# A hybrid encoder step with a PEER layer on one core: store of rel_line in pieces, u and wq loads over all partitions, 32 more frames by fetched rows

## The chip, the cores and the metric

The kernel runs on one NeuronCore of a Trainium2 chip. The metric is device time in microseconds (us) for one execution of the whole program. The time before is the median of 3 runs. One further execution was profiled, and all rows below come from it.

## The reference, cut to what matters

One layer of a streaming encoder handles 512 prompt frames and 32 sample frames, 1024 channels each. First come an input projection, chunk-band attention with a relative-position bias, an mLSTM memory, and a merge. Then comes the PEER layer, in which every frame picks 16 experts for each of 8 heads (128 picks) out of 16384 single-neuron experts:

```python
q = (xb @ wq).reshape(nb, PEER_HEADS, 2, PEER_DKEY // 2)
s = jnp.einsum('nhpd,hpkd->nhpk', q, sub_keys)
sv, si = lax.top_k(s, PEER_TOPK)
...
fv, fi = lax.top_k(cand, PEER_TOPK)
eidx = jnp.take_along_axis(cidx, fi, axis=-1)
g = jax.nn.softmax(fv, axis=-1)
u = expert_u[eidx]
vv = expert_v[eidx]
act = jax.nn.gelu(jnp.einsum('nhkd,nd->nhk', u, xb), approximate=False)
return jnp.einsum('nhk,nhkd->nd', (g * act), vv)
```

All arithmetic is float32. `expert_u` and `expert_v` are tables of 16384 rows of 1024 floats (64 MB each).

## The kernel before, in words

The program is a row of blocks, each with one hand-written instruction list per engine: SP (SyncE) issues nearly all DMAs, POOL (GpSimd) the indirect ones, and semaphores tie the lists together. DMAs issued by SP go into one queue, q1, in program order. POOL's indirect DMAs go into q0.

**project.** Weight tiles of 128 columns (512 KB) are loaded by `load_tile(i)` into `w_raw`, which has two slots, split into a high and a low part by POOL (`split(i)`, L470 and L472), and multiplied by PE (L363, 48 matmuls of 272 columns for a pair of high and low parts and a tile of queries or keys). `load_tile(i)` waits until tile i-2 is split. After tile 5 SP also stores `rel_line`: 8 partitions of `work`, one per head, 768 floats each, written 128 times over into a DRAM table of 8 x 128 rows (3 MB). The attention reads it back much later, skewed. The weight loads behind it are in the same queue.

**queries.** `peer_wq` is loaded in two halves (`w[0]`, `w[1]`, 2 MB each) and split by ACT (`split_weights`) and POOL; ACT's first split stands in its list between the evictions `xn_high` of the normalised frames, so the wait for the first half holds them too. The first three blocks of `u` are loaded here as well.

**search, the u stage.** A loop over 128 blocks of 128 experts. `hidden.load(n)` brings block n (128 rows of `peer_u`, 512 KB) into one of `USLOTS` = 3 slots of `u_nat` by four DMAs; DVE transposes it in 32 x 32 squares (L1291) and subtracts the high part (`uT_low`, L1303), ACT makes the high part (L1298), and PE multiplies the block with all dense frames (L1311): 8 x 3 matmuls of N columns. ACT applies gelu, and SP stores the result (`hidden`). Because of the square transposes, a partition group a (of 32) must hold quarter a of the channels of all rows. `load(n+3)` waits for the transpose of block n. Beside this DVE sorts the scores and picks the experts in steps that `Plan` spreads over the blocks; POOL, ACT and PE turn the picks of each dense frame into a routing matrix, four frames to a batch, which SP stores in groups of 16 frames. The frames that are not dense are handled by fetched rows: POOL gathers 128 rows of `peer_u`, one to a partition (L1229), and DVE forms 128 dot products (L1239), through a ring of RING = 3 row buffers. `ALL` = 96 gathers do the sample frames (32 of them) and the last 64 prompt frames (64 of them, two sets of picks side by side).

**experts, the v stage.** The same again with `peer_v`: 128 blocks of one 512 KB load each, 24 matmuls of N columns (L1888), ACT and DVE splitting `v` and the weighted hidden values (L1834, L1859, L1861), and per eight blocks two loads of 1792 KB of `hidden` and `routing`. The 96 gathers are repeated on `peer_v`, and DVE adds them up (`gathered.add`, L1261). **finish** sums both ways and normalises.

Of the kernel before, what the change touches and what calls it, by code (L numbers as in the profile page):

```python
# [14 lines left out]
P = 128  # L15
# [18 lines left out]
FETCHED = P // 2  # L34
SETS = P // FETCHED
HALVED = P - FETCHED
# [14 lines left out]
LATE = 2  # L51
AHEAD_LOADS = 64 if HALVED else 48
MORE = PH * TOPK // SETS
ALL = PICKS + MORE
# [36 lines left out]
def program(nc, x_prompt, x_sample, cache_att_k, cache_att_v, state_mlstm_C, state_mlstm_n, state_mlstm_m,  # L91
# [4 lines left out]
    with ExitStack() as whole:  # L96
# [13 lines left out]
        k.same = keep("same_frame", [P, TS + FETCHED])  # L110
# [25 lines left out]
        k.area0, k.area2 = area[0][:, :], area[2][:, :]  # L136
# [19 lines left out]
        with ExitStack() as last:  # L156
            hold = holder(last)
            gathered.acc = hold("gathered_acc", [P, 2, D])
# [58 lines left out]
def project(nc, k, hold, x_prompt, x_sample, cache_att_k, cache_att_v, state_mlstm_C, state_mlstm_n,  # L217
# [165 lines left out]
    with nc.Block() as block:  # L383
        @block.sync
        def _(sp):
# [44 lines left out]
            sp.wait_ge(line_stored, 16)  # L430
# [188 lines left out]
        def _(dve):  # L619
# [85 lines left out]
            dve.wait_ge(line_stored, 16)  # L705
# [500 lines left out]
class Gathered:  # L1206
# [3 lines left out]
    def __init__(self, nc, k, keep, peer_u, peer_v):  # L1210
        self.nc, self.k, self.peer_u, self.peer_v = nc, k, peer_u, peer_v
        self.rows = keep("gathered_rows", [P, RING, D])
        self.x = keep("gathered_x", [P, 2, D])
# [8 lines left out]
    def fetch(self, pool, m):  # L1222

        pool.wait_ge(self.index_ready, 1)
        if m % ALL >= PICKS:
            pool.wait_ge(self.more_ready, 32 * SETS)
# [4 lines left out]
                                          ).then_inc(self.fetched[m % RING], 16)  # L1231

# [3 lines left out]
    def dot(self, dve, m):  # L1236
        self.arrived(dve, m)
        row = self.rows[:, m % RING, :]
        self.nc.vector.scalar_tensor_tensor(out=row, in0=row, scalar=1.0, in1=self.x[:, 0 if m < PICKS else 1, :], op0=ALU.mult, op1=ALU.mult,  # L1239
# [6 lines left out]
    def weigh(self, dve):  # L1246
        dve.wait_ge(self.weight_ready, 1)
        dve.wait_ge(self.more_ready, 32 * SETS)
# [3 lines left out]
    def add(self, dve, m):  # L1252
# [3 lines left out]
        acc = self.acc[:, 0 if m < PICKS else 1, :]  # L1256
        if m in (0, PICKS):
# [7 lines left out]
class Hidden:  # L1265
# [60 lines left out]
def queries(nc, k, hold, hidden, gathered, norm2_g, peer_wq, peer_sub_keys):  # L1326
# [16 lines left out]
    with nc.Block() as block:  # L1343
# [8 lines left out]
        def _(sp):  # L1352
# [15 lines left out]
            sp.wait_ge(row_scaled, 2)  # L1368
            for g in range(SETS - 1):
# [602 lines left out]
```

## Time and profile before

| what | value |
|---|---|
| time before, median of 3 runs | 2185.53 us (2179.06 to 2189.41) |
| the profiled execution's own time | 2187.16 us |
| its span, first to last instruction | 2185.4 us |
| TensorE clock granted, mean | 0.961 of full speed |
| PE busy (matmul) | 2011.7 us, 92% of the span |
| DVE, ACT, POOL busy | 59%, 42%, 36% |
| u stage, first to last matmul | 749.4 to 1509.9 us |
| v stage, first to last matmul | 1523.0 to 2165.1 us |

Busy time of PE has to be read with care, since matmuls are pipelined: one lasts 0.36 us in the trace where the next starts 0.20 us after it. The distance between starts is the price of one. The share of the DMA engines is a mean over 16 of them: a share of 0.5 may mean sixteen engines half of the time, or eight of them all of the time.

### The profile page before, as it was taken

The numbers are of one execution on the slowest core, as the hardware profiler recorded it, in microseconds if no ns is written. First come the engines' busy times: TensorE is split into PE (matmuls) and PEld (weight loads), VectorE is DVE, ScalarE is ACT, GpSimd is POOL, SyncE is SP. The second block draws the span as 40 slices with busy tenths as digits, with TensorE's granted clock in tenths as the row PEclk, the third lists the DMA queues.
The fourth block names the chain that finished last, engine by engine and source line by source line (L and its number), as shares of the span: only waits on it lengthen the run. The fifth ranks groups of instructions, "written<-read, shape, count | busy, mean of one in ns | idle before, by whom it ended". The sixth has DMA issues, their size and how long they took to land. (4 is left out here: it accounts for less than half of the span.)

```text
span 2185.4 us, 32122 instructions
## 1 busy us (share of the span) xinstructions
PE 2011.7 (92%) x11629; PEld 1826.0 (84%) x11629; DVE 1282.9 (59%) x2482; ACT 918.6 (42%) x2008; POOL 797.6 (36%) x780
## 2 busy tenths in 40 slices
PE   7299987998996999999999999996999999999997
PEld 6298876886895998898999999996989889998896
DVE  2014352334613299999999855552566666666666
ACT  4012112224314233585888888882333323323333
POOL 4142322322321201485898888880011111111110
PEclk9699988999997999999999999998999999999999
DMA  6431135222606166788889899988679879889873
GB/s 150 71 87 39 39 127 91 81 77 89 210 20 137 41 178 184 203 256 239 254 233 264 247 265 265 259 255 271 221 253 293 284 252 298 284 273 298 269 252 108
DMA packets 304465, 421.70 MB, mean 193 GB/s; under 512 B 32116, under 2 KB 248692, under 8 KB 300724
## 3 DMA queue, kind: packets, MB, share of 16 engines
q1 hardware_dynamic: 276660, 318.98, 50.4%
q0 software_dynamic: 27648, 100.68, 15.0%
q8 instruction: 93, 1.52, 0.3%
q14 instruction: 64, 0.52, 0.1%
HBM read 346.43 MB, written 72.42 MB: 192 GB/s over the span
## 5 line engine op out<-in xcount | busy, mean ns | idle before, releaser
L1311 PE MATMUL ps<-x_high,uT_high 128*128 128x448 f32 x1024 | 383.9, 375 | 15.8 <-DVE uT_low L1303 15.8
L1888 PE MATMUL ps<-hid_high,v_high 128*128 128x448 f32 x1024 | 376.9, 368 | 22.8 <-DVE hid_low L1861 22.8
L1555 POOL TENSOR_SCALAR area<-iota_row,chosen 128x128 f32<-128x128 f32 x448 | 376.5, 854 | 2.6
L1888 PE MATMUL ps<-hid_low,v_high 128*128 128x448 f32 x1024 | 375.7, 367 | 0.0
L1888 PE MATMUL ps<-hid_high,v_low 128*128 128x448 f32 x1024 | 375.7, 367 | 0.0
L1311 PE MATMUL ps<-x_high,uT_low 128*128 128x448 f32 x1024 | 375.3, 367 | 0.0
L1311 PE MATMUL ps<-x_low,uT_high 128*128 128x448 f32 x1024 | 374.9, 366 | 0.0
L1834 ACT CAST v_high<-area 128x1024 fp32r<-128x1024 f32 x128 | 134.2, 1048 | 448.2 <-PE ps L1888 369.7
L1229 POOL DMA_INDIRECT gathered_rows<-in_peer_v_dram,gathered_index x96 | 96.8, 1009 | 570.1 <-DVE gathered_acc L1261 481.5
L1859 DVE TENSOR_TENSOR v_low<-area,v_high 128x1024 fp32r<-128x1024 f32 x128 | 156.8, 1225 | 233.7 <-ACT v_high L1834 233.7
L1303 DVE TENSOR_TENSOR uT_low<-u_turned,uT_high 128x1024 fp32r<-128x1024 f32 x128 | 159.3, 1244 | 158.8 <-ACT uT_high L1298 158.8
L1888 PEld LDWEIGHTS ps<-hid_high,v_high 128*128 128x128 f32 x1024 | 192.6, 188 | 44.0 <-DVE v_low L1859 25.8
L1311 PEld LDWEIGHTS ps<-x_high,uT_high 128*128 128x128 f32 x1024 | 194.0, 189 | 34.5 <-DVE uT_low L1303 20.0
L363 PE MATMUL ps<-xnT_high,w_high 128*128 128x272 f32 x576 | 176.3, 306 | 42.1 <-POOL w_low L472 41.0
L1888 PEld LDWEIGHTS ps<-hid_low,v_high 128*128 128x128 f32 x1024 | 192.7, 188 | 17.1
L1888 PEld LDWEIGHTS ps<-hid_high,v_low 128*128 128x128 f32 x1024 | 192.6, 188 | 17.2
L1311 PEld LDWEIGHTS ps<-x_high,uT_low 128*128 128x128 f32 x1024 | 193.4, 189 | 14.8
L1311 PEld LDWEIGHTS ps<-x_low,uT_high 128*128 128x128 f32 x1024 | 194.1, 190 | 13.7
L1229 POOL DMA_INDIRECT gathered_rows<-in_peer_u_dram,gathered_index x96 | 108.2, 1128 | 251.3 <-DVE gathered_rows L1239 176.0
L1291 DVE STREAM_TRANSPOSE u_turned<-u_nat 128x1024 uint32<-128x1024 uint32 x128 | 158.7, 1240 | 29.0 <-DMA u_nat<-in_peer_u_dram 27.8
L363 PE MATMUL ps<-xnT_high,w_low 128*128 128x272 f32 x576 | 169.1, 294 | 0.0
L363 PE MATMUL ps<-xnT_low,w_high 128*128 128x272 f32 x576 | 168.9, 293 | 0.0
(289 smaller groups left out, 3731.5 us busy)
## 6 DMA issues: line engine op xcount, KB each, us to landing
u_nat<-in_peer_u_dram SPq DMA_DIRECT2D x512, 128.0 KB, 4.7
area<-in_peer_v_dram SPq DMA_DIRECT2D x128, 512.0 KB, 5.3
hidden<-gelu_out SPq DMA_DIRECT2D x128, 224.0 KB, 3.3
routing<-dense SPq DMA_DIRECT2D x28, 1024.0 KB, 6.1
w_raw<-in_w_in_dram SPq DMA_DIRECT2D x44, 512.0 KB, 4.0
area<-hidden SPq DMA_DIRECT2D x8, 1792.0 KB, 8.6
gelu_in<-hidden SPq DMA_DIRECT2D x8, 1792.0 KB, 9.5
routing_in<-routing SPq DMA_DIRECT2D x8, 1792.0 KB, 16.7
```

Source lines behind the costliest of these rows:

```text
L363: ins = nc.tensor.matmul(pe_out, a(kk), b(kk), start=(kk == 0 and p == 0), stop=(kk == KD - 1 and p == 2))
L1229: self.nc.gpsimd.indirect_dma_start(self.rows[:, m % RING, :], None, table[0], bass.IndirectOffsetOnAxis(ap=self.index[:, m % ALL:m % ALL ...
L1291: self.nc.vector.transpose(self.u_turned[:, n % 2, :, :].bitcast(U32).rearrange("p b (g i) -> p g b i", i=BLK), self.u_nat[:, n % USLOTS, ...
L1303: self.nc.vector.tensor_tensor(self.low[:, n % 2], self.u_turned[:, n % 2], self.high[:, n % 2], ALU.subtract).then_inc(self.low_done, 1)
L1311: ins = self.nc.tensor.matmul(self.k.ps[:, b, 0:N], w[:, b, kk, :], x[:, kk, 0:N], start=(kk == 0 and p == 0), stop=(kk == KD - 1 and p == 2))
L1555: ins = nc.gpsimd.tensor_scalar(first[:, b % AREAS, f, :], iota[:, :], chosen[:, 0, c:c + 1], None, ALU.is_equal)
L1834: nc.scalar.copy(v_high[:, n % 2, :], v_nat[:, n % V, :]).then_inc(v_high_done, 1)
L1859: nc.vector.tensor_tensor(v_low[:, n % 2, :], v_nat[:, n % V, :], v_high[:, n % 2, :], ALU.subtract).then_inc(v_low_done, 1)
L1888: ins = nc.tensor.matmul(ps[:, kk, 0:N], v[:, b, kk * P:(kk + 1) * P], h[:, b, :], start=(n == 0 and p == 0), stop=(n == P - 1 and p == 2))
```

## The change

Three edits go together. (1) `MORE` is now a list of two groups of fetched prompt frames, frames 64 to 127 of the last prompt tile as before and frames 32 to 63 beside them in four sets of 32 partitions. `HALVED` goes from 64 to 32, N from 448 to 416 columns, the gathers `ALL` from 96 to 128 in each stage, the routing batches from 112 to 104; the copies that spread indices and weights go from 4 DMAs to 12. In the v stage the adds are spread evenly over the blocks. (2) The store of `rel_line` is cut into `PIECES` = 8 of 16 rows per head, one behind each of tiles 5 to 12. (3) Each of the four DMAs of a u block now takes 32 whole rows of `peer_u` and writes all 128 partitions, where it took a quarter of the channels of 128 rows and wrote 32 partitions; the loads of `peer_wq` change in the same way, from 4 DMAs a half to 8.

```diff
-FETCHED = P // 2
-SETS = P // FETCHED
-HALVED = P - FETCHED
+MORE = [(P - 96, 32), (P - 64, 64)]
+HALVED = min(lo for lo, _ in MORE)
...
+PIECES = 8
...
+SETS = [P // f for _, f in MORE]
+TAKEN = [PH * TOPK // n for n in SETS]
+FROM = [PICKS + sum(TAKEN[:j]) for j in range(len(MORE) + 1)]
+ALL = FROM[-1]
...
-                if i == 5:
-
-
+                if 5 <= i < 5 + PIECES:
                     sp.wait_ge(line_done, 1)
-                    sp.dma_start(k.line_dram, bcast(line, 1, P)).then_inc(line_stored, 16)
+                    rows = slice((i - 5) * P // PIECES, (i - 4) * P // PIECES)
+                    sp.dma_start(k.line_dram[:, rows], bcast(line, 1, P // PIECES)).then_inc(line_stored, 16)
...
-        for a in range(QUARTERS):
-            sp.dma_start(self.u_nat[a * BLK:(a + 1) * BLK, v, :].rearrange("i (g d) -> i g d", g=P // BLK),
-                         self.peer_u[0, n * P:(n + 1) * P, a * D // QUARTERS:(a + 1) * D // QUARTERS].rearrange("(g i) d -> i g d", i=BLK)
+        for g in range(QUARTERS):
+            rows = n * P + g * BLK
+            sp.dma_start(self.u_nat[:, v, g * 256:(g + 1) * 256], self.peer_u[0, rows:rows + BLK, :].rearrange("i (a d) -> a i d", a=QUARTERS)
                          ).then_inc(self.u_loaded[v], 16)
...
-                for a in range(QUARTERS):
-                    sp.dma_start(w[c][a * BLK:(a + 1) * BLK, :, :],
-                                 peer_wq[0, a * D // QUARTERS:(a + 1) * D // QUARTERS, c * 512:(c + 1) * 512].rearrange("(b j) n -> j b n", j=BLK)
+                for b in range(KD):
+                    sp.dma_start(w[c][:, b, :], peer_wq[0].rearrange("(a b j) n -> a b j n", a=QUARTERS, j=BLK)[:, b, :, c * 512:(c + 1) * 512]
                                  ).then_inc(wq_loaded[c], 16)
...
-                if n >= 8 and n % 5 != 0 and (n - 8) * 4 // 5 < ALL:
+                while added[0] < min(ALL, (n - 6) * ALL / (P - 14)):
                     gathered.add(dve, added[0])
                     added[0] += 1
```

**SP in project.** The store of `rel_line` (source `work`) among the loads of weight tiles; the shape is that of the destination. Before:

```order
L399 DMA w_raw<-in_w_in_dram 128x8x128 x4
L418 DMA rel_line<-work 1024x1x768
L399 DMA w_raw<-in_w_in_dram 128x8x128 x22
L420 DMA out_dram<-x 128x4x512
L421 DMA out_dram<-x 32x512
```

Of the change:

```order
L402 DMA w_raw<-in_w_in_dram 128x8x128 x4
L420 DMA rel_line<-work 8x16x768
L402 DMA w_raw<-in_w_in_dram 128x8x128
L420 DMA rel_line<-work 8x16x768
L402 DMA w_raw<-in_w_in_dram 128x8x128
```

One store ahead of 22 tile loads has become eight, each with one tile load behind it.

**SP in queries and at the start of search.** The loads of `peer_wq` into `area0` and `area2` (printed as `area`), and of the first u blocks. Before:

```order
L1357 DMA g_row<-in_norm_g_dram 128x1024
L1360 DMA area<-in_peer_wq_dram 32x8x512 x8
L1284 DMA u_nat<-in_peer_u_dram 32x4x256 x12
L1367 DMA gathered_x<-gathered_x 32x1024 x3
L1370 DMA gathered_x<-gathered_x 64x1024
```

Of the change:

```order
L1364 DMA g_row<-in_norm_g_dram 128x1024
L1367 DMA area<-in_peer_wq_dram 128x1x512 x16
L1292 DMA u_nat<-in_peer_u_dram 128x1x256 x12
L1373 DMA gathered_x<-gathered_x 32x1024 x3
L1380 DMA gathered_x<-gathered_x 32x1024 x3
L1380 DMA gathered_x<-gathered_x 64x1024
```

The destination of a u DMA is 128 partitions of one run of 256 floats where it was 32 partitions of four. The source, which is not printed, is `i (a d) -> a i d` in the diff: 4 quarters outermost, then 32 rows, where it was 32 rows outermost, then 4 groups.

**DVE in the u stage, around the picks of the second sort.** L1239 (before) and L1246 (change) are the dot products of a fetched row. Before:

```order
L1683 MAX_INDEX fi<-fv,area 128x8 x8
L1239 SCALAR_TENSOR_TENSOR gathered_rows,gathered_pre<-gathered_rows,gathered_x 128x1024
L1291 STREAM_TRANSPOSE u_turned<-u_nat 128x4x8x32
L1303 TENSOR_TENSOR uT_low<-u_turned,uT_high 128x1024
L1733 TENSOR_TENSOR picked<-fv 128x128
```

Of the change:

```order
L1699 MAX_INDEX fi<-fv,area 128x8 x8
L1246 SCALAR_TENSOR_TENSOR gathered_rows,gathered_pre<-gathered_rows,gathered_x 128x1024 x2
L1298 STREAM_TRANSPOSE u_turned<-u_nat 128x4x8x32
L1310 TENSOR_TENSOR uT_low<-u_turned,uT_high 128x1024
L1749 TENSOR_TENSOR area<-fv 128x128
```

Some blocks now have two dot products where none had more than one.

## Rows read from the trace of the kernel before

**Rows 1.** Windows of the u stage, two parts of it, the v stage.

```profile
core 0: us, PE busy (x) PEld busy (x) DVE busy (x) ACT busy (x) POOL busy (x), PEclk, DMA share, GB/s
749.00:1510.00 761.00, 742.47 (x4125) 688.01 (x4108) 609.38 (x1373) 528.64 (x1295) 487.66 (x547) 0.99 0.83 237
793.00:1231.00 438.00, 424.84 (x2352) 391.30 (x2351) 417.50 (x1096) 297.46 (x712) 263.95 (x294) 1.00 0.82 233
1231.00:1458.00 227.00, 227.00 (x1295) 213.71 (x1294) 136.56 (x150) 187.65 (x501) 200.43 (x227) 1.00 0.91 258
1523.00:2167.00 644.00, 632.49 (x3073) 577.11 (x3074) 406.06 (x480) 192.97 (x256) 93.94 (x93) 1.00 0.81 261
```

**Rows 2.** Sources L1311 and L1888: ns min/median/max, first and last start in us.

```profile
L1311 PE MATMUL ps<-x_high,uT_high x1024: 361/364/740, 749.4 to 1509.9; 128*128 128x448 f32 x171
...
L1888 PE MATMUL ps<-hid_high,v_high x1024: 362/368/712, 1523.0 to 2165.1; 128*128 128x448 f32 x171
```

**Rows 3.** Timeline of PE, 448 columns (54 matmuls) and 272 columns (81 matmuls).

```profile
1700.96 0.36 PE L1888 MATMUL ps<-hid_low,v_high 128*128 128x448 f32 x1
...
1711.70 0.36 PE L1888 MATMUL ps<-hid_high,v_high 128*128 128x448 f32 x1
...
28.40 0.29 PE L363 MATMUL ps<-xnT_high,w_low 128*128 128x272 f32 x1
...
38.46 0.29 PE L363 MATMUL ps<-xnT_low,w_high 128*128 128x272 f32 x1
```

**Rows 4.** Waits of the whole kernel: total us, times, longest.

```profile
PE ps L363 <- POOL w_low L472: 41.0, 1, 41.0
```

**Rows 5.** Timeline of SP's queue, 30 to 260 us.

```profile
36.03 0.82 SPq L418 DMA_DIRECT2D rel_line<-work  x1
43.31 205.69 SPq L399 DMA_DIRECT2D w_raw<-in_w_in_dram  x19
```

**Rows 6.** Tile w_raw, 0 to 240 us: issue to landing.

```profile
DMA to landing us min/median/max: 3.7/3.9/57.9
```

**Rows 7.** Timeline of POOL, splits of weight tiles.

```profile
101.22 1.04 POOL L470 CAST w_high<-w_raw 128x1024 fp32r<-128x1024 f32 x1 [54.50 <-DMA w_raw<-in_w_in_dram]
...
147.61 1.04 POOL L470 CAST w_high<-w_raw 128x1024 fp32r<-128x1024 f32 x1 [7.17 <-PE ps L363]
```

**Rows 8.** Windows of 4 us in project, columns as in rows 1.

```profile
56.00:60.00 4.00, 4.00 (x34) 4.00 (x34) 0.50 (x1) 0.00 (x0) 0.00 (x0) 1.00 0.47 51
60.00:64.00 4.00, 3.79 (x31) 3.57 (x29) 0.68 (x2) 0.00 (x0) 0.00 (x0) 1.00 0.72 113
...
92.00:96.00 4.00, 0.00 (x0) 0.00 (x0) 0.00 (x0) 0.00 (x0) 0.00 (x0) 0.50 0.71 116
...
104.00:108.00 4.00, 3.18 (x14) 3.21 (x15) 0.00 (x0) 0.00 (x0) 3.92 (x3) 0.50 0.47 131
...
136.00:140.00 4.00, 4.00 (x36) 4.00 (x35) 0.85 (x2) 0.00 (x0) 3.92 (x3) 1.00 0.46 125
```

**Rows 9.** Window in merge around one load of w_out, 128 partitions.

```profile
584.00:588.00 4.00, 4.00 (x32) 4.00 (x33) 2.38 (x7) 1.86 (x3) 0.00 (x0) 1.00 0.71 246
```

**Rows 10.** The page: DMA queues, and the issues of u loads.

```profile
q1 hardware_dynamic: 276660, 318.98, 50.4%
q0 software_dynamic: 27648, 100.68, 15.0%
...
u_nat<-in_peer_u_dram SPq DMA_DIRECT2D x512, 128.0 KB, 4.7
```

**Rows 11.** Timeline of ACT in queries.

```profile
684.70 1.04 ACT L1383 CAST wq_high<-area 128x1024 fp32r<-128x1024 f32 x1 [6.89 <-DMA area<-in_peer_wq_dram]
```

**Rows 12.** Windows of 5 us in queries, loads of wq, then of u.

```profile
685.00:690.00 5.00, 1.65 (x8) 1.21 (x8) 3.18 (x12) 5.00 (x16) 2.48 (x2) 0.50 1.07 209
...
695.00:700.00 5.00, 5.00 (x24) 5.00 (x24) 4.44 (x6) 0.00 (x0) 0.00 (x0) 0.51 1.11 239
```

**Rows 13.** Groups of DVE, 793 to 1231 us, and tile gathered_rows in the v stage.

```profile
L1239 DVE SCALAR_TENSOR_TENSOR gathered_rows<-gathered_rows,gathered_x 128x1024 f32<-128x1024 f32 x58 | 74.0, 1275 | 1.9
...
L1261 DVE SCALAR_TENSOR_TENSOR gathered_acc<-gathered_rows,gathered_weight,gathered_acc x94: 1275/1277/1281, 1567.1 to 2159.0; 128x1024 f32<-128x1024 f32 x94
```

More of the change, by code:

```diff
@@ L109, in program @@
         k.ones = keep("ones", [P, P])
-        k.same = keep("same_frame", [P, TS + FETCHED])
+        k.same = keep("same_frame", [P, TS + P - HALVED])
         k.x = keep("x", [P, NT, D])
@@ L1231, in fetch, with part @@
                                           ).then_inc(self.fetched[m % RING], 16)
+    @staticmethod
+    def part(m):
+        return sum(m >= f for f in FROM[:-1])
     def arrived(self, eng, m):
@@ L1238, in dot @@
         row = self.rows[:, m % RING, :]
-        self.nc.vector.scalar_tensor_tensor(out=row, in0=row, scalar=1.0, in1=self.x[:, 0 if m < PICKS else 1, :], op0=ALU.mult, op1=ALU.mult,
+        self.nc.vector.scalar_tensor_tensor(out=row, in0=row, scalar=1.0, in1=self.x[:, self.part(m), :], op0=ALU.mult, op1=ALU.mult,
                                             accum_out=self.pre[:, m:m + 1]).then_inc(self.used, 1)
@@ L1367, in _ @@
                 sp.dma_start(gathered.x[g * TS:(g + 1) * TS, 0, :], gathered.x[0:TS, 0, :]).then_inc(gathered.x_ready, 16)
-            sp.wait_ge(row_scaled, 2)
-            for g in range(SETS - 1):
-                sp.dma_start(gathered.x[g * FETCHED:(g + 1) * FETCHED, 1, :], gathered.x[HALVED:P, 1, :]).then_inc(gathered.x_ready, 16)
-            sp.wait_ge(gathered.x_ready, 16 * (EXTRA - 1 + SETS - 1))
+            sp.wait_ge(row_scaled, 1 + len(MORE))
+            copies = EXTRA - 1
+            for j, (lo, frames) in enumerate(MORE):
+                for g in range(SETS[j]):
+                    if g * frames != lo:
+                        copies += 1
+                        sp.dma_start(gathered.x[g * frames:(g + 1) * frames, 1 + j, :], gathered.x[lo:lo + frames, 1 + j, :]).then_inc(gathered.x_ready, 16)
+            sp.wait_ge(gathered.x_ready, 16 * copies)
         @block.scalar
@@ L1515, in step @@
                     sp.wait_ge(pick_done, 1)
-                    for g in range(SETS):
-                        half, picks = slice(g * FETCHED, (g + 1) * FETCHED), slice(g * MORE, (g + 1) * MORE)
-                        sp.dma_start(gathered.index[half, PICKS:], flat[HALVED:P, picks]).then_inc(gathered.more_ready, 16)
-                        sp.dma_start(gathered.weight[half, PICKS:], picked[HALVED:P, 2, picks]).then_inc(gathered.more_ready, 16)
+                    for j, (lo, frames) in enumerate(MORE):
+                        rows, mine = slice(lo, lo + frames), slice(FROM[j], FROM[j + 1])
+                        for g in range(SETS[j]):
+                            to, picks = slice(g * frames, (g + 1) * frames), slice(g * TAKEN[j], (g + 1) * TAKEN[j])
+                            sp.dma_start(gathered.index[to, mine], flat[rows, picks]).then_inc(gathered.more_ready, 16)
+                            sp.dma_start(gathered.weight[to, mine], picked[rows, 2, picks]).then_inc(gathered.more_ready, 16)
                 for b in plan.routing.get(n - 3, []):
@@ L1920, in _ @@
                 if t == 3:
-                    for c in range(2):
-                        ins = nc.tensor.matmul(ps[HALVED:P, 2 * t + c, :], same[:, TS:], gathered.acc[:, 1, c * 512:(c + 1) * 512], start=True, stop=True)
+                    for j, (lo, frames) in enumerate(MORE):
+                        cols = slice(TS + lo - HALVED, TS + lo - HALVED + frames)
+                        for c in range(2):
+                            ins = nc.tensor.matmul(ps[lo:lo + frames, 2 * t + c, :], same[:, cols], gathered.acc[:, 1 + j, c * 512:(c + 1) * 512],
+                                                   start=True, stop=True)
                 ins.then_inc(turned, 1)
```

39 lines of the change are left out of this document (21 added, 18 removed).

## Prediction

> **What bounds the kernel now.** I read the windows by stage first, then the timelines inside the stages. In the u stage, 761 us long, the reader is to see two engines near their limit and a third resource close behind: PE is busy 742 us, DVE 609 us, and the sixteen DMA engines 0.83 of the time [rows 1]. In its part from 793 to 1231 DVE is busy 417.5 of 438 us (95%); from 1231 to 1458 DVE falls to 60%, PE never stops and the DMA share is 0.91. The v stage is PE alone: 24 matmuls a block start 0.2027 us apart ((1711.70 - 1700.96)/53) [rows 3], so 128 blocks need 623 us of the 642 us between first and last [rows 2], at a DMA share of 0.81 [rows 1]. In project one wait stands out: PE stood 41.0 us for a weight tile [rows 4]. The tile was late because its load, issued at 43.3 behind the store of `rel_line` (36.0), landed 57.9 us later [rows 5, 6], and POOL could split it only at 101.2 [rows 7].
>
> **What the store tells of the DMA engines.** While it runs alone the share is 0.47 and the rate 51 GB/s [rows 8]. At 60 to 64 the rate is 113: (113 - 51) x 4 us is 248 KB, nearly half of a 512 KB tile, and the share rises to 0.72. The same comes again at 92 to 96 (116 GB/s). Half of a tile lands at once, the other half waits for the end of the store. I read this as eight engines full with the store and eight free. The store's source is `work[0:8]` repeated 128 times, so its outermost dimension is 8, while its destination has 1024 rows. An outermost count of 8 on one side alone kept the DMA to 8 engines.
>
> The Trainium skill has this as a rule, in "DMA: Bandwidth & Descriptors", section "Why a DMA increments its semaphore by 16 and not by 1": a DMA takes the largest number of engines, up to 16, that divides the outermost dimension of both of its sides. For the new u loads, sides of 128 and of 4, the page says 4 engines, and always the lowest-numbered ones; for the old, 32 and 32, it says 16. By a mere reading of "over all partitions" they would use all 16 (first rival). The store's share agrees with the page; no row of before shows a DMA with an outermost 4 of this size.
>
> **The change part by part.**
>
> *(1) The u loads: +419 us.* The new source is `a i d`, 4 outermost. Going from the store, each of the 512 u loads and 16 wq loads now runs on 4 engines. That they are always the same four is my assumption (a DMA's own choice would be made anew from the same counts); then a quarter of the engines does all the u work. The rate of one engine: a `w_out` load, 1 KB runs into 128 partitions as the new u loads, shows 246 GB/s at share 0.71, so 246/(16 x 0.71) = 21.7 GB/s [rows 9]. A block is 524 KB, 131 KB per engine, 6.04 us; 125 blocks that are not loaded ahead make 755 us on each of the four. They carry a sixteenth of all the rest as well: 0.83 x 761 = 632 us in the stage now [rows 1], of which u itself is 33 KB per block and engine. That is 1.5 us at 21.7 GB/s, 1.8 at the mean of queue q1 (50.4% of 2185 us for 319 MB) [rows 10], 2.7 at the 12.2 GB/s of rows 12 (209/(16 x 1.07)). I take 2.0, since these loads are slower than the queue's mean but not as crowded as in rows 12; 125 x 2.0 = 250, rest 382 us. More gathers: 192 gathers cost 15.0% of 2185 us, 1.71 us of every engine each [rows 10], 32 of them 55 us. The smaller hidden and routing stores save some 12 us. Sum on the four engines: 755 + 382 + 55 - 12 = 1180 us against 761 now. Nothing hides it: three slots are refilled in order, and a full queue is full all stage long. So +419 us. Bounds: with packets overlapping to a share of 1.11 as in rows 12, 1180/1.11 = 1063, +302; with u at 1.5 us today the rest is 62 larger, +481; with the new loads at 16.4 GB/s, between the 12.2 and 21.7 above, 8.0 us a block, 1425, +664.
>
> *(2) 32 columns fewer: 0 in the u stage.* From 448 to 272 columns the distance falls from 0.2027 to 0.1257 us (10.06/80) [rows 3], 0.44 ns a column, so 32 columns are 14.0 ns, 0.34 us a block and 43 us a stage. In the u stage PE waits for the four DMA engines, about 9.4 us a block, and its gain is idle time. The same covers the 32 added dots: the plan puts 78 instead of 58 of them between blocks 8 and 81, 20 x 1.275 us = 25 us of DVE [rows 13]. If that cover is gone they cost: 417.5 + 25.5 = 443 us of DVE in a stretch that takes 438 now [rows 1].
>
> *(3) The v stage: -15 us.* PE gives 43 us. 32 more adds at 1.277 us are 41 us of DVE [rows 13], 447 of 601 us, covered. The DMA work is 0.81 x 644 = 522 us, plus 55 for gathers, less some 12 for smaller hidden and routing loads: 565 in 601 us, 0.94, and nearly 1 where the gathers stand, without the first and last blocks. The bursts of two big loads per eight blocks then delay `v` loads more than the 19 us of idle that there is now (642 - 623). I take a third of the gain; bounds -43 and 0.
>
> *(4) The store in pieces: -35 us.* The bytes and engines stay: about 61 us (3.1 MB at 51 GB/s [rows 8]), 7.7 us a piece, again 8 engines. Between pieces each tile needs 33 KB per engine at 125/(16 x 0.46) = 17 GB/s [rows 8], 1.9 us. So a tile comes every 9.6 us where PE uses 48 x 0.1257 = 6.0. PE has six tiles ahead, until 63. Going through: tile 6 lands by 49, tile 7 at 58, 8 at 68, then 77, 87, 97; with 3.5 us of splitting PE waits about 9 us in three or four parts and ends tile 11 near 108, where it did so at 147.6 (POOL's wait for PE ends there [rows 7]). That is 40; I take 35, because short waits can bring the half clock that 104 to 108 shows [rows 8]. Bounds -25 and -41, the whole wait [rows 4].
>
> *(5) queries: +14 us.* The first half of wq, 2.1 MB, takes 10 us at the 209 GB/s of rows 12; on four engines it is 524 KB each, 24 us. ACT stood waiting for it at 684.7 [rows 11] with all evictions behind it, PE behind them. The second half and the u blocks are needed 20 us later each; covered. Bounds 0 and +25.
>
> *(6) Small:* 8 more copies of indices, a reduce, two matmuls at the end: 0 to 3 us, taken as 0.
>
> Sum: 2187.2 - 35 + 14 + 419 - 15 = **2570 us**, from the profiled execution's own time (2187.2, span 2185.4), which is within 0.1% of the median shown.
>
> **The rivals.**
>
> *All 16 engines after all (the other side), 0.13.* For it: engines might be dealt out by destination partitions, or each load might take the next four in turn, and the store's half share could come from its source in 8 partitions. Then the loads get faster: the old ones, 32 partitions each, ran at 12.2 GB/s per busy engine [rows 12], the 128-partition load at 21.7 [rows 9]. The Trainium skill ("SBUF — State Buffer", section "Door 1: The DMA port swizzle (why [64,N] ≈ [32,N])") says that 32 partitions reach half of the SBUF ports; rows 12 against rows 9 agree. Time: -35 for the store, -5 in queries (half of 10 us), 0 between 793 and 1231, since DVE needs 443 there, -8 behind it (46 blocks x 0.34 is 15, of which POOL, 200 of 227 us busy [rows 1], gives back half), -15 in v: 2124 us. It decides from the point where a u block takes less than (761 + 36 - 425)/125 = 3.0 us of every engine, 425 being the other work in (1) and 36 the net of the other edits. Against it: half a tile landing twice [rows 8].
>
> *Slower still, 0.05.* Four engines, and each slower because all runs of a quarter go through one engine, or PE at half clock in its idle-filled blocks (24 matmuls of 0.19 x 2 = 9.1 us, and with routing more than the 9.4). At 16.4 GB/s: 2187.2 - 35 + 14 + 664 - 15 = 2815.
>
> *The pieces do nothing, 0.10, inside the forecast's range.* Eight pieces in the same queue leave the same sum of work before tile 13; if pieces and tiles didn't overlap with PE as above, the 35 us are lost: 2605.
>
> *Hidden anyway, 0.02.* Packets from several queues overlap so well that the u stage is no longer: 2187 - 10 or so, no change.
>
> **How the numbers follow.** The forecast, four engines, has 0.80 with the pieces' rival inside, and its range is made of the bounds of (1): low 2570 - 117 - 20 = about 2430, high 2570 + 62 + 50 for the lost store gain and half clocks, and somewhat toward the slow rival, 2760. The first rival (0.13) stays outside, so does most of the slow one. Within 0.5% of before is about what a measurement of this kernel can't tell from no change. Faster by more: 0.13; within: 0.02; slower by more: 0.85.
>
> **What would show it.** In the profile after: the u stage longer than 1050 us, DMA share near 0.5 to 0.6 in it though DVE waits for `u_nat` loads in nearly every block; landing of a u load far above 4.7 us [rows 10]; PE idle about 4 us a block. ACT's wait for wq near 20 us. The store: no 41 us wait, several of 2 to 5. v stage 620 to 640 us with a share above 0.9. Wrong would be: u loads landing in 3 to 5 us at a share of 0.85, then the first rival holds.

## The result

The changed kernel takes **2500.09 us** (median of 4 runs, 2495.38 to 2504.15) against 2184.11 us for the kernel before (4 runs in all): a ratio of 1.1446, 95% interval 1.141 to 1.1481. The forecast was 2570 us with a range of 2430 to 2760. The profiled execution has a span of 2502.3 us, 316.9 longer than before.

The difference is placed by the starts of each stage's first instruction. The norm that opens queries is the first `area<-x` on ACT; it stood at 663.59 before:

```profile
663.59 1.06 ACT L175 ACTIVATE area<-x 128x1024 f32<-128x1024 f32 x1 [27.01 <-PEq L996]
```

The same instruction after, and then ACT's first split of `wq` (timeline of ACT, after; [rows 11] has that of before):

```profile
619.08 1.06 ACT L178 ACTIVATE area<-x 128x1024 f32<-128x1024 f32 x1 [27.01 <-PEq L998]
...
648.98 1.04 ACT L1393 CAST wq_high<-area 128x1024 fp32r<-128x1024 f32 x1 [17.91 <-DMA area<-in_peer_wq_dram]
```

The sources of the two big matmuls after (ns min/median/max, first and last start; [rows 2] before):

```profile
L1318 PE MATMUL ps<-x_high,uT_high x1024: 344/353/716, 713.4 to 1785.4; 128*128 128x416 f32 x171
```

```profile
L1904 PE MATMUL ps<-hid_high,v_high x1024: 344/351/687, 1797.8 to 2480.2; 128*128 128x416 f32 x171
```

| stretch | before | after | difference | forecast |
|---|---|---|---|---|
| start to norm | 663.6 | 619.1 | -44.5 | -35 |
| norm to first u matmul | 85.8 | 94.3 | +8.5 | +14 |
| first u matmul to first v matmul | 773.6 | 1084.4 | +310.8 | +419 |
| first v matmul to end of span | 662.4 | 704.5 | +42.1 | -15 |
| sum | 2185.4 | 2502.3 | +316.9 | +383 |

The windows of the u stage and of the v stage after (columns as in [rows 1]):

```profile
713.00:1786.00 1073.00, 806.38 (x4062) 762.82 (x4044) 641.28 (x1437) 511.26 (x1223) 439.42 (x547) 0.88 0.54 180
1797.80:2481.00 683.20, 612.03 (x3072) 600.00 (x3072) 436.13 (x511) 189.20 (x256) 144.48 (x125) 0.94 0.80 265
```

In the u stage every engine has idle time, and the DMA engines, which seem idle too, went from 0.83 to 0.54 [rows 1]. What the engines waited for is in the list of waits of the whole kernel after (total us, times, longest):

```profile
DVE u_turned L1298 <- DMA u_nat<-in_peer_u_dram: 414.2, 108, 14.8
...
ACT gelu_out L1326 <- DMA hidden<-gelu_out: 342.8, 71, 16.1
...
PE ps L1318 <- DVE uT_low L1310: 265.6, 104, 11.0
...
ACT v_high L1850 <- DMA area<-in_peer_v_dram: 141.8, 23, 11.0
```

The same waits before:

```profile
ACT v_high L1834 <- DMA area<-in_peer_v_dram: 78.4, 14, 7.0
...
DVE u_turned L1291 <- DMA u_nat<-in_peer_u_dram: 27.8, 13, 12.3
...
ACT gelu_out L1319 <- DMA hidden<-gelu_out: 8.2, 1, 8.2
```

DVE stood 108 times for a u block, where it did so 13 times before. PE stood behind DVE. The stores of `hidden` are late as well, though the change did not touch them but for their width: they share q1 with the loads. The last row after belongs to the v stage; this wait was there before and has grown, from 14 to 23 times and from 78.4 to 141.8 us.

The page's DMA queues after ([rows 10] before): q1 moved 8 MB less, but its packets took 38.7% of 2502 us x 16 engines where they took 50.4% of 2185 us. In the mean a packet took less time, and the stage took more.

```profile
q1 hardware_dynamic: 266652, 310.99, 38.7%
q0 software_dynamic: 36864, 134.23, 16.6%
```

### The profile page after: what moved, and what is told of

Same layout as the page of the kernel before. It is cut to its first block and busy times, and to the rows that moved or that the text cites. A ratio compares the mean times of both kernels' runs of the same rounds, so it can differ in the third digit from the quotient of the medians.

```text
span 2502.3 us, 32153 instructions
## 1 busy us (share of the span) xinstructions
PE 2055.4 (82%) x11569; PEld 1924.4 (77%) x11569; DVE 1346.2 (54%) x2580; ACT 897.6 (36%) x1936; POOL 800.3 (32%) x812
## 3 DMA queue, kind: packets, MB, share of 16 engines
q1 hardware_dynamic: 266652, 310.99, 38.7%
## 5 line engine op out<-in xcount | busy, mean ns | idle before, releaser
L1318 PE MATMUL ps<-x_high,uT_high 128*128 128x416 f32 x1024 | 412.7, 403 | 266.0 <-DVE uT_low L1310 265.6
L1904 PE MATMUL ps<-hid_high,v_high 128*128 128x416 f32 x1024 | 373.8, 365 | 82.8 <-DVE hid_low L1877 82.8
L1318 PE MATMUL ps<-x_low,uT_high 128*128 128x416 f32 x1024 | 395.6, 386 | 0.0
L1318 PE MATMUL ps<-x_high,uT_low 128*128 128x416 f32 x1024 | 395.5, 386 | 0.0
L1904 PE MATMUL ps<-hid_low,v_high 128*128 128x416 f32 x1024 | 370.7, 362 | 0.0
L1904 PE MATMUL ps<-hid_high,v_low 128*128 128x416 f32 x1024 | 369.8, 361 | 0.0
L1231 POOL DMA_INDIRECT gathered_rows<-in_peer_v_dram,gathered_index x128 | 147.4, 1151 | 548.2 <-DVE gathered_acc L1268 440.7
L1571 POOL TENSOR_SCALAR area<-iota_row,chosen 128x128 f32<-128x128 f32 x416 | 302.7, 746 | 2.4
L1326 ACT ACTIVATE gelu_out<-ps 128x416 f32<-128x416 f32 x128 | 66.2, 517 | 524.0 <-DMA hidden<-gelu_out 342.8
L1268 DVE SCALAR_TENSOR_TENSOR gathered_acc<-gathered_rows,gathered_weight,gathered_acc 128x1024 f32<-128x1024 f32 x125 | 160.0, 1280 | 22.2 <-DMA gathered_rows<-in_peer_v_dram,gathered_index 20.2
```

The lines of the kernel that those rows point to most:

```text
L1231: self.nc.gpsimd.indirect_dma_start(self.rows[:, m % RING, :], None, table[0], bass.IndirectOffsetOnAxis(ap=self.index[:, m % ALL:m % ALL ...
L1268: ins = self.nc.vector.scalar_tensor_tensor(out=acc, in0=row, scalar=w, in1=acc, op0=ALU.mult, op1=ALU.add)
L1318: ins = self.nc.tensor.matmul(self.k.ps[:, b, 0:N], w[:, b, kk, :], x[:, kk, 0:N], start=(kk == 0 and p == 0), stop=(kk == KD - 1 and p == 2))
L1326: self.nc.scalar.activation(self.out[:, b, :], self.k.ps[:, b, 0:N], ACT.Gelu).then_inc(self.gelu_done, 1)
L1571: ins = nc.gpsimd.tensor_scalar(first[:, b % AREAS, f, :], iota[:, :], chosen[:, 0, c:c + 1], None, ALU.is_equal)
L1904: ins = nc.tensor.matmul(ps[:, kk, 0:N], v[:, b, kk * P:(kk + 1) * P], h[:, b, :], start=(n == 0 and p == 0), stop=(n == P - 1 and p == 2))
```

## The experiments

### The three edits apart

**e1_pieces**: the kernel before with only the store of `rel_line` in pieces.

```diff
-                if i == 5:
+                if 5 <= i < 5 + PIECES:
                     sp.wait_ge(line_done, 1)
-                    sp.dma_start(k.line_dram, bcast(line, 1, P)).then_inc(line_stored, 16)
+                    rows = slice((i - 5) * P // PIECES, (i - 4) * P // PIECES)
+                    sp.dma_start(k.line_dram[:, rows], bcast(line, 1, P // PIECES)).then_inc(line_stored, 16)
```

> The kernel before with the store of rel_line in eight pieces and nothing else. My theory (the pieces give all of what project gained, 44.5 us between the trace's start and the end of merge in the changed kernel): 2184 - 44 = 2140 us, with the splits of tile 8 to 13 every 7.8 us. Rival (the pieces alone give less, part of the gain came with the other edits): 2150 to 2184.

Measured: 2139.15 us, ratio 0.9818 (0.9789 to 0.9848) to the kernel before. The norm of queries starts at 614.45, 49.1 earlier, and POOL splits a tile every 7.9 us, as the theory has it; u and v stage are as before.

**e2_loads**: the kernel before with only the new u and `wq` loads.

```diff
-        for a in range(QUARTERS):
-            sp.dma_start(self.u_nat[a * BLK:(a + 1) * BLK, v, :].rearrange("i (g d) -> i g d", g=P // BLK),
-                         self.peer_u[0, n * P:(n + 1) * P, a * D // QUARTERS:(a + 1) * D // QUARTERS].rearrange("(g i) d -> i g d", i=BLK)
+        for g in range(QUARTERS):
+            rows = n * P + g * BLK
+            sp.dma_start(self.u_nat[:, v, g * 256:(g + 1) * 256], self.peer_u[0, rows:rows + BLK, :].rearrange("i (a d) -> a i d", a=QUARTERS)
```

> The kernel before with the new loads of u and wq and nothing else: 448 columns, 96 gathers, one store. My theory (every one of these loads runs on the same four engines, which are then full): the four engines have 755 us of u and 382 us of other work, at the overlap of 1.1 that the changed kernel showed 1034 us of u stage against 761, and 9 us more in queries: about 2184 + 273 + 9 = 2466 us. Rival (the loss in the u stage needs the 32 added gathers or the DVE work too, not the loads alone): 2190 to 2300.

Measured: 2467.07 us (one run). Window of its u stage:

```profile
756.00:1788.00 1032.00, 820.51 (x4106) 740.37 (x4106) 606.00 (x1373) 537.00 (x1295) 425.76 (x547) 0.92 0.52 175
```

The loads alone make 272 us of u stage, so the rival, that the gathers or DVE's work are needed for the loss, is refuted.

**e3_old_loads**: the changed kernel with the old u and `wq` loads (the diff above the other way round).

> The changed kernel with the old loads of u and wq: pieces, 416 columns and 128 gathers stay. My theory: project -44, queries 0, u stage about as before (DVE has 443 us of work where it had 438 us of time, a few us back in the later blocks: -8), v stage +41 as in the changed kernel since nothing there changes: about 2173 us. Rival (the v stage was slow only because of what the new loads left behind): v stage 600 to 620 us, 2110 to 2130.

Measured: 2188.96 us, ratio 1.0025 (1.0007 to 1.0043). That is 16 us above what was expected: the v stage came as slow as expected, but the u stage did not get 8 us shorter than before, it got 7 longer. Against e1_pieces, what differs is 416 dense columns and 32 more fetched rows in each stage. It costs 50 us. The windows show where:

```profile
703.00:1471.00 768.00, 709.65 (x4051) 685.10 (x4044) 644.76 (x1437) 504.51 (x1223) 523.07 (x547) 0.98 0.88 251
1483.00:2165.00 682.00, 613.39 (x3072) 601.51 (x3072) 436.08 (x512) 188.97 (x256) 145.09 (x125) 0.94 0.80 265
```

The u stage is 8 us longer than in e1_pieces (767.7 against 759.6 between matmuls), the v stage 40 (681.6 against 641.9). So the v stage's loss comes with the columns and the rows, and has nothing to do with the new loads. Which of the two brings it is asked of e7_fewer below.

### What of the u loads is slow

**e5_flat**: the kernel before with DMAs of the same size into all 128 partitions, but with the source's pieces as one dimension of 128.

```diff
+            sp.dma_start(self.u_nat[:, v, g * 256:(g + 1) * 256], self.peer_u[0, rows:rows + BLK, :].rearrange("i (a d) -> (i a) d", a=QUARTERS)
```

> The kernel before with u loads that write all 128 partitions from whole rows as the new ones do, but with a source whose outermost dimension is 128 (quarter and row taken as one dimension), so that rows and quarters stand in other places of the tile: the products of the u stage are of permuted data, the work is the same. My theory (the outermost 4 is what costs): u stage 745 to 761 us, 2170 to 2184 us, u loads landing faster than 4.7 us. Rival (writing 128 partitions from whole rows is what is slow): u stage 1000 us or more, 2450 us.

Measured: 2179.44 us, ratio 0.9995 (0.998 to 1.0011). Its u stage moved the old bytes at the old speed with less time in the engines, a share of 0.74 against 0.83:

```profile
749.00:1510.00 761.00, 740.71 (x4101) 686.30 (x4099) 608.41 (x1373) 528.28 (x1297) 488.19 (x547) 0.99 0.74 239
```

Writing 128 partitions is a small relief of the DMA engines here; a u load took 4.7 us to land in the median, as before, and not less as expected. The loss lies in the order of the dimensions.

**e9_outer8, e10_outer4, e11_outer2**: only the outermost count is varied, at 8, 4 and 2. A DMA has 128 pieces of 1 KB each time, and the pieces inside one outermost step lie side by side in memory.

```diff
+            sp.dma_start(self.u_nat[:, v, g * 256:(g + 1) * 256],
+                         self.peer_u[0, n * P:(n + 1) * P, :].rearrange("(h g i) (a d) -> h g (i a) d", h=8, g=QUARTERS, a=QUARTERS)[:, g]
```

> The kernel before with only its u loads changed: four DMAs a block, each of 128 pieces of 1 KB into 128 partitions, the pieces ordered as 8 outermost by 16 by 256 elements (other rows and quarters land in each partition than the reference wants, so the output differs; bytes, pieces and everything behind them stay). The run with 128 outermost took 2179 us (u stage 757), the run with the change's own loads, 4 outermost, 2467 (u stage 1033). Theory (the outermost count is the number of engines that carry the DMA): eight engines carry 382 + 125 x 3.02 = 760 us in the u stage, below or at what the stage takes anyway with the overlap that the others showed, so u stage 757 to 790, time 2180 to 2215. Rival (only a count that is a multiple of 16 is spread at all, others run at the four engines' pace): like 4 outermost, 2440 to 2470.

> The same with 4 outermost by 32 by 256: the outermost step is now one of 32 rows, and the pieces inside it lie one behind the other in memory, where the change's own loads step over a quarter of the columns. Theory: four engines as in the change's loads, u stage about 1030, time 2184 + 272 = 2456 (2420 to 2480). Rival (what costs is that one outermost step gathers 1 KB pieces that lie 4 KB apart, not the count): as with 128 outermost, 2180.

> The same with 2 outermost by 64 by 256. Theory: two engines carry 382 + 125 x 12.06 = 1890 us, over an overlap of 1.0 to 1.14 as seen so far, u stage 1650 to 1890, time 3070 to 3310. Rival as for the other two: 2180.

Measured: 2181.4, 2452.06 and 3160.74 us (one run each). The windows of the three u stages, in this order:

```profile
746.00:1507.00 761.00, 742.70 (x4128) 687.68 (x4112) 611.05 (x1373) 528.60 (x1295) 490.34 (x547) 0.99 0.73 237
```

```profile
738.00:1770.00 1032.00, 823.18 (x4112) 742.35 (x4106) 607.07 (x1373) 536.97 (x1295) 425.46 (x547) 0.91 0.52 175
```

```profile
745.00:2482.00 1737.00, 1030.93 (x4108) 912.97 (x4108) 599.21 (x1373) 542.30 (x1295) 365.37 (x547) 0.75 0.31 104
```

With x for what the 500 refilled loads (125 blocks) put on one engine at a count of 4, and R for all else that this engine does in the stage, a count of 4 gives R + x = 1032 and a count of 2 gives R + 2x = 1737. So x = 705 us (5.64 us a block, 131 KB at 23.2 GB/s) and R = 327 us. For a count of 8 that makes 327 + 353 = 680 us, less than what PE and DVE need, and the stage stays at 761. Since x and R are worked out from two of the three times, only the third tests them, and it only as a bound. The rate has a direct row of its own: from 1212 to 1217 us of the trace of e11_outer2, where hardly anything else moves, 44 to 46 packets of 1 KB start in each us, which is 23 GB/s on each of two engines.

The times alone leave open whether the engines are the same ones each time. If each DMA took its next few engines in turn and ran beside the others, the count of 2 would cost little; if each also waited for the one before it, the loads could be as slow as here. The packets and landings that the traces hold settle it. Packets of 1 KB under way at a time in the u stage: 2 is the most frequent number in e11_outer2 (63% of the time), 4 in e10_outer4 (36%) and in the changed kernel (34%), 8 in e9_outer8. And every `hidden` store, which is not changed, leaves 16 landings. In e11_outer2 the store issued at 1200.6 has 14 of them at 1204.8 to 1204.9 and the other two at 1208.1 and 1209.7. It is so all along the stage: over 1 us behind the eighth landing come exactly 2 of the 16 in 106 of 114 stores of e11_outer2 (those whose landings can be told apart), exactly 4 in 95 of 112 of e10_outer4 and in 104 of 114 of the changed kernel, and none in 97 of 127 before. At counts of 2 and 4 just as many engines are behind all along the stage, and the rest are free, so the set is a fixed one.

**e4_half**: half of each block by two new loads, half by four old ones of 64 KB.

```diff
+        for g in range(2):
+            rows = n * P + g * BLK
+            sp.dma_start(self.u_nat[:, v, g * 256:(g + 1) * 256], self.peer_u[0, rows:rows + BLK, :].rearrange("i (a d) -> a i d", a=QUARTERS)
+                         ).then_inc(self.u_loaded[v], 16)
+        for a in range(QUARTERS):
+            sp.dma_start(self.u_nat[a * BLK:(a + 1) * BLK, v, 512:D].rearrange("i (g d) -> i g d", g=2),
```

> The kernel before with each u block loaded half by two DMAs of the new form (64 rows as 32 partitions by 4 pieces of 1 KB, outermost count 4) and half by four of the old form (half a quarter of the columns each, outermost count 32). 96 fetched rows, 448 columns, wq as before. If the new form uses 4 of 16 engines and always the same ones, those four carry per block 1/4 x 512 KB/4 of the old half plus all of the new half's 1/4: by the rows 3.02 us for the new half and 0.75 for the old, with the 382 us of the rest of the stage 382 + 125 x 3.77 = 853 us, and at the overlap of 1.11 that the new form showed 770 us, so the u stage moves from 761 to 765 to 800 us and the time is 2185 to 2225. A rival in which each new DMA costs a fixed amount wherever it lies, half of the 272 us that four of them a block cost: u stage 897 and time 2320.

Measured: 2228.39 us (one run), u stage 803.0 between matmuls, +42. That is the theory's side, 3 us above its bounds in both numbers, and far from the rival's 2320. With the fitted numbers the four engines need 327 + 353 + 94 (125 x 0.75 for the old half) = 774 us; the 29 us above it are not explained. PE and DVE are near their own limit there too, so late blocks of either kind may add up; that is a guess.

### The v stage

The changed kernel's queue on SP around one set of `hidden` and `routing` loads (timeline of SP; a merged row has the number of its DMAs at the end), and ACT's splits behind it:

```profile
1983.64 14.24 SPq L1836 DMA_DIRECT2D area<-in_peer_v_dram  x4
2002.61 0.38 SPq L1829 DMA_DIRECT2D area<-hidden  x1
2003.03 0.70 SPq L1830 DMA_DIRECT2D area<-routing  x1
2003.78 14.32 SPq L1836 DMA_DIRECT2D area<-in_peer_v_dram  x1
```

```profile
2013.25 1.06 ACT L1850 CAST v_high<-area 128x1024 fp32r<-128x1024 f32 x1 [3.04 <-PE ps L1904]
...
2025.72 1.04 ACT L1850 CAST v_high<-area 128x1024 fp32r<-128x1024 f32 x1 [10.98 <-DMA area<-in_peer_v_dram]
```

The single `v` load behind the routing load kept SP for 14.32 us, until 2018.1; then it had to land, and ACT stood 10.98 us for it. The old kernel has the same hold, 8.9 to 13.9 us long, once in eight blocks; the longest:

```profile
2040.93 13.87 SPq L1820 DMA_DIRECT2D area<-in_peer_v_dram  x1
```

A block there takes 24 x 0.2027 = 4.9 us, so three blocks in hand last 14.6. With 416 columns a block takes 4.54 us (581.5/128, in e6_split below) and they last 13.6. The hold alone would about fit into that; with the landing and the split behind it, it does not.

**e6_split**: e3_old_loads with the routing load in `PARTS` = 4 DMAs, one behind each of four `v` loads. Each takes 6 or 7 of the NGRP = 26 groups of 16 columns (the expectation below counts the groups wrongly; the share of a quarter is right).

```diff
-                sp.dma_start(routing[q % 2].rearrange("j g a n -> j g (a n)"),
-                             k.route_dram[:, :, q * OCT:(q + 1) * OCT, :].rearrange("g j a n -> j g (a n)")).then_inc(in_loaded[q % 2], 16)
+            def load_part(q, i):
+                g = slice(i * NGRP // PARTS, (i + 1) * NGRP // PARTS)
+                sp.dma_start(routing[q % 2][:, g].rearrange("j g a n -> j g (a n)"),
+                             k.route_dram[g, :, q * OCT:(q + 1) * OCT, :].rearrange("g j a n -> j g (a n)")).then_inc(in_loaded[q % 2], 16)
...
+                    if 3 <= n % OCT < 3 + PARTS:
+                        load_part(n // OCT + 1, n % OCT - 3)
```

> The third run (the changed kernel with the old u and wq loads; u stage 767.7, v stage 681.6, span 2186.6) with one edit: in the v stage the routing load of eight blocks, one DMA of 128 columns by 8 groups, becomes four DMAs of two groups each, one behind each of four successive v loads on SP's queue. Its v stage showed 14 us on SP from the moment the whole routing load was issued until the v load behind it was, and eight-block sums of 42 to 45 us with one block of 9 to 11 in them; the others took 4.5 to 4.6. Theory A (the v load waits behind the big routing load, and with blocks of 4.5 us the three v buffers no longer cover it): the long block goes, eight blocks take about 8 x 4.7 = 37.6 us, the v stage 16 x 37.6 = about 600 us, the time about 2189 - 80 = 2110 us. Theory B (the v stage is bound by the total that the DMA engines move; there the window showed a share of 0.80): the long blocks are spread, but the v stage stays at 670 to 690 and the time at 2175 to 2195. Between: 2130 to 2160 would say that both hold a part.

Measured: **2092.45 us** (2086.31 to 2095.77), ratio 0.9607 (0.9578 to 0.9635) to the kernel before, the fastest of all. Its SP queue, and the window of its v stage:

```profile
1627.26 0.38 SPq L1831 DMA_DIRECT2D gelu_in<-hidden  x1
1627.68 0.75 SPq L1843 DMA_DIRECT2D area<-in_peer_v_dram  x1
1628.47 0.49 SPq L1835 DMA_DIRECT2D routing_in<-routing  x1
1631.51 0.33 SPq L1843 DMA_DIRECT2D area<-in_peer_v_dram  x1
1631.88 0.43 SPq L1835 DMA_DIRECT2D routing_in<-routing  x1
1635.85 1.85 SPq L1843 DMA_DIRECT2D area<-in_peer_v_dram  x1
```

```profile
1486.00:2068.00 582.00, 581.00 (x3072) 575.47 (x3072) 437.03 (x512) 189.46 (x257) 148.95 (x125) 1.00 0.90 311
```

No `v` load keeps SP for more than 4.2 us now, and PE has 1 us of idle time in 582. The v stage is 100 us shorter than in e3_old_loads, more than the 80 expected, and the time 18 us below the 2110. PE's busy time tells how: 3072 matmuls took 613.39 us there at a mean clock of 0.94, and 581.00 here at 1.00. So 32 of the 100 us were matmuls at the lower clock, which the granted clock shows in the stage with the idle gaps and not in the one without, and 68 were the gaps. The rival, that the total of the DMA engines bounds the stage, falls: they moved 311 GB/s at a share of 0.90.

**e8_split448**: e1_pieces (448 columns, 96 fetched rows) with the same split.

> The first run (the kernel before with the store in pieces; 448 dense columns, 96 fetched rows a stage, old loads; 2139 us, v stage 641.9) with the same split of the routing load into four. Theory A: the v load behind the routing load was late here too (eight-block sums of 39 to 41 us against 8 x 4.75 = 38 without), so 1 to 2 us per eight blocks come back, some 16 to 30 us: 2110 to 2125 us. Theory B (the DMA total bounds the v stage): no change, 2139. If A holds for both, 416 columns against 448 is read off as the difference of this run and the other of the pair: about 0 to -15 us.

Measured: 2120.0 us, ratio 0.9748 (0.9703 to 0.9792), v stage 624.7. That bears out theory A: the split gives 17 us of v stage here and leaves PE without a gap. Against e6_split, on the same chip, 32 columns fewer and 32 fetched rows more are worth 624.7 - 581.5 = 43.2 us in the v stage and cost 12 in the u stage (770.2 against 757.9). They gain 27.5 us in all, beyond the 0 to 15 expected.

**e7_fewer**: e3_old_loads with 96 instead of 128 fetched rows in the v stage.

```diff
-            for m in range(RING, ALL):
+            for m in range(RING, 96):
                 gathered.fetch(pool, ALL + m)
...
-                while added[0] < min(ALL, (n - 6) * ALL / (P - 14)):
+                if n >= 8 and n % 5 != 0 and (n - 8) * 4 // 5 < 96:
```

> The third run (changed kernel, old u and wq loads) with 96 instead of 128 fetched rows in the v stage; the last 32 fetches and their adds are left out, so the output misses their part. The 416 dense columns of the v stage stay, so TensorE's work per block is that of the changed kernel, and the DMA total is about that of the kernel before. If the v stage's loss of 40 us comes from faster blocks overrunning the v load behind the routing load, it stays near 680 (at least 665), time about 2175 to 2189. If it comes from the 32 added fetches (32 x 256 KB in the DMA engines, which share 0.80 of the window), the v stage falls to about 640, time about 2147.

Measured: 2123.79 us (one run), v stage 622.3, below what either theory gave.

```profile
1478.00:2101.00 623.00, 594.93 (x3072) 584.59 (x3072) 396.63 (x481) 189.35 (x256) 95.19 (x93) 0.98 0.80 263
```

Beside e1_pieces (448 columns, 96 rows: 641.9) and e3_old_loads (416 columns, 128 rows: 681.6) this run parts the two halves of the edit. The 32 columns alone shorten the v stage by 20 us, where full use of PE would give 43. The 32 added rows then lengthen it by 59 us (PE's idle time grows from 28 to 69 us, its busy time from 594.93 to 613.39). "Rows" means the fetches, their adds, and the even spreading of the adds, which this run takes back as well; which of the three it is, no run separates.

Both halves act on the same wait. `v_high` waited 97.6 us for `v` loads here, 140.5 in e3_old_loads and 80.0 in e1_pieces. Means over the 14 later sets of `hidden` and `routing` loads, in us:

| run | hold of SP | issue of the held `v` load to its split | three blocks | PE's gap |
|---|---|---|---|---|
| e1_pieces | 11.1 | 17.9 | 14.6 | 0.7 |
| e7_fewer | 10.9 | 17.5 | 13.6 | 2.0 |
| e3_old_loads | 12.5 | 20.4 | 13.6 | 4.9 |

The gap is what the second number exceeds the third by, less 1.9 to 2.6 us. Fewer columns leave the held load as it is and shorten what covers it; the added rows make the load itself 2.9 us later, 1.6 of them in the hold. With the split, 41 us below this run, neither is felt.

**e12_after_split**: the changed kernel with its own loads and the split of e6_split.

> The changed kernel as it is, with its own loads, and the routing load of the v stage in four pieces. If the v stage's term is the queue on SP and no more, its v stage falls from 682.8 to the 581 us that the same edit gave with the old loads, the u stage stays at 1072, and the time is 2500 - 101 = 2399 us (2385 to 2415).

Measured: 2403.82 us (one run), v stage 581.4, u stage 1071.5. The two losses are independent and add up.

```profile
713.00:1785.00 1072.00, 809.02 (x4072) 766.23 (x4073) 640.58 (x1438) 511.22 (x1223) 440.05 (x547) 0.88 0.55 180
1797.00:2380.00 583.00, 581.20 (x3071) 575.99 (x3072) 437.96 (x513) 190.59 (x259) 147.04 (x125) 0.99 0.90 311
```

## Why the prediction was right, and where it was not

**(1) The u loads: mechanism right, +419 forecast, +311 measured.** Four fixed engines carry each load. The outermost counts of 2, 4, 8 and 128 fit the rule that was taken from the store's half share; counts that are no power of two were not tried. The store itself leaves 8 landings at 98.9 to 99.5 in the trace of before, so its eight engines are right too. The Trainium skill's page "DMA: Bandwidth & Descriptors", section "Why a DMA increments its semaphore by 16 and not by 1", has it too; both of its parts, the number of engines and that they are the same ones each time, agree with the times and with the landings above (2 of 16 late at a count of 2, 4 of 16 at 4). The prediction had called the second part an assumption. The prediction's two mis-sized terms are x and R. It took 755 us for the new loads, fitted are 705 (23.2 GB/s against the 21.7 of [rows 9]); it took 382 for the rest, fitted are 327, which puts the old loads at (632 - 327)/125 = 2.4 us a block and engine where 2.0 was taken. With the gathers' 55 and the 12 saved as forecast, 705 + 327 + 55 - 12 = 1075 us, and the stage took 1072; this sum was not used for the fit. Of these terms the 55 - 12 = 43 can be seen alone: the u stage of the changed kernel is 40 us longer than that of e2_loads (1072.4 against 1032.7). The lower bound, 1063, came out near that for another reason: it divided the sum by an overlap, where two terms themselves were smaller.

**(2) 32 fewer columns in the u stage: right.** In the slow stage they are worth nothing. With the old loads they cost 8 us (e3_old_loads against e1_pieces), as the step said for the case that the cover is gone: 443 us of DVE in 438.

**(3) The v stage: wrong in sign, -15 forecast, +42 measured (2 of them are the tail's), outside its bounds of -43 and 0.** The prediction put the 32 added rows at no cost: 41 us of adds, "covered", and 55 us of gathers inside 565 us of DMA work in 601. For the delayed `v` loads it said "I take a third of the gain; bounds -43 and 0". For the columns alone that third was about right (-15 forecast, -20 in e7_fewer against e1_pieces). The step that failed is the term of the rows, put at nothing and measured at +59. The mistake was to price the DMA work as a share of a mean, which could at most eat the gain. It is a wait in a queue: the held `v` load is split 17.5 us after its issue, three blocks in hand cover 13.6 and some 2 us more are covered besides, the rows add 2.9 us to the first number, and the gaps that follow bring lower-clock matmuls with them. The stage had a share of 0.80 and not the "above 0.9" that was to show it. The row to read was in the trace of before: a `v` load that kept SP for 13.9 us. Once the queue is mended the term is the -43 of PE's columns (43.2 measured between e8_split448 and e6_split), with the rows covered as the prediction had them.

**(4) The pieces: -44.5 (-49.1 alone) against -35, beyond the bound of -41.** PE's waits for weight tiles fell from 41.0 us to this (waits of PE up to 240 us, after):

```profile
PE ps L366 <- POOL w_low L474: 1.2, 1, 1.2
```

The forecast had about 9 us of waits left, from a tile every 9.6 us. They came every 7.9 us, as POOL's splits show (after):

```profile
63.07 1.04 POOL L472 CAST w_high<-w_raw 128x1024 fp32r<-128x1024 f32 x1 [4.16 <-DMA w_raw<-in_w_in_dram]
...
70.97 1.04 POOL L472 CAST w_high<-w_raw 128x1024 fp32r<-128x1024 f32 x1 [4.40 <-DMA w_raw<-in_w_in_dram]
...
78.80 1.04 POOL L472 CAST w_high<-w_raw 128x1024 fp32r<-128x1024 f32 x1 [4.30 <-DMA w_raw<-in_w_in_dram]
```

The failed part is the 1.9 us that each tile was to take after its piece. In windows of 4 us (columns as in [rows 8]):

```profile
60.00:64.00 4.00, 4.00 (x34) 4.00 (x34) 0.90 (x2) 0.00 (x0) 0.93 (x1) 1.00 0.78 181
64.00:68.00 4.00, 4.00 (x35) 4.00 (x34) 0.50 (x1) 0.00 (x0) 2.50 (x2) 1.00 0.47 51
```

The first moved (181 - 51) x 4 = 520 KB more than a piece alone does, a whole tile, beside the piece. The period is then about a piece's own time, the 7.7 us of the forecast. Of the 44.5 us, 39.8 are this wait; the other 4.7 have no row of their own. A likely part is the clock: before, 104 to 108 shows 0.50 [rows 8], after, all of 92 to 108 shows 1.00. But such a difference is also within what traces of the same code differ by: the norm starts at 653.7 to 663.6 in the seven with the store whole, and at 614.5 to 619.9 in the seven with it in pieces. Between the means of the two groups lie 42 us, so the bound of -41 was missed by little.

**(5) queries: +14 forecast, +8.5 measured.** ACT's wait grew from 6.89 [rows 11] to 17.91 us; with the 23.2 GB/s of the fit half of `wq` takes 22.6 us on four engines, not 24.

**(6)** The tail grew by 1.8 us (from the last v matmul's start to the end of the span, 20.3 before and 22.1 after), within the 0 to 3 given; it lies in the table's last stretch.

So the sum was 66 us too high on the profiled span (383 against 317): term (1) was 108 too large, (3) was 57 too small, (4) and (5) were 15 too large together. Two errors of opposite sign made the sum look better than its terms. The first rival (all 16 engines) is refuted by e10_outer4 and e11_outer2; its time of 2124 us would have been wrong too, since e3_old_loads shows that the v stage loses 39 us without any slow load.

## What to carry to other kernels

Before a load is rewritten to reach more partitions, read the outermost dimension of both sides of the new access pattern: put one there that 16 divides, or 8 if the engines have room, and never 4 or 2 for a stream. A low mean share of the DMA engines beside a consumer that waits for each load is the sign of a few full engines. Where a small, urgent load follows a big one in a queue, compare the time from the issue of the small load to its use with the buffers times the block time, before making the blocks faster and above all before adding traffic; cut the big load and lay the pieces between the small ones.

## What the runs showed that was not expected

One DMA issue can hold SP for 14 us: the `v` load behind a 1664 KB routing load stood 14.32 us in issue, against 0.33 us in the median, and its successors with it; with the routing load in quarters the longest hold in e6_split was 4.2 us.

A stream confined to four engines did not only lower the rate of its own loads. The stores of `hidden` landed late too: ACT stood 342.8 us for them in 71 waits, where it did so once, for 8.2 us, before. Their landings show why: 12 of the 16 came early, and the four on the full engines came late, in 104 of 114 stores.

Idle gaps of 4.0 to 6.5 us, one in eight blocks, in a stage that PE otherwise fills cost nearly half as much again in lower-clock matmuls: 68 us of gaps and 32 us of slower matmuls in e3_old_loads against e6_split.
